# Mixed layer of a two-block transformer: a rotation moved, low-rank tiles reordered, the first output weights split during attention, two heads' logits interleaved

**Profiler page.** How to read it: one execution, slowest core, us unless ns; L and a number is a source line. 1 busy time by engine, 2 the same in 40 slices (tenths; PEclk the granted TensorE clock), 3 DMA queues, 4 the chain that set the end, 5 groups by cost and what they waited for, 6 DMA issues and landing times.

```text
span 2863.4 us, 34879 instructions
## 1 busy us (share of the span) xinstructions
PE 2761.1 (96%) x13042; PEld 2223.0 (78%) x13042; DVE 1772.7 (62%) x2698; ACT 1125.3 (39%) x1654; POOL 66.0 (2%) x38
## 2 busy tenths in 40 slices
PE   8999999899999999999999899999999999979996
PEld 6888878687788887888878687788887878768774
DVE  5566655574556556556556574556558744478886
ACT  4121232576412114222232576412125443357775
POOL 0000000000000000000000000000000000012220
PEclk9999999999999999999999999999999999989998
DMA  7222233300422322222243100422323212279995
GB/s 199 88 88 97 95 79 82 61 2 26 132 88 88 112 93 96 96 88 88 91 92 82 39 1 26 133 88 88 102 93 86 83 60 74 107 268 364 369 363 224
DMA packets 245321, 324.44 MB, mean 113 GB/s; under 512 B 68480, under 2 KB 214024, under 8 KB 232800
## 3 DMA queue, kind: packets, MB, share of 16 engines
q1 hardware_dynamic: 237872, 309.83, 33.4%
q0 software_dynamic: 5584, 11.02, 1.5%
q10 hardware_dynamic: 1760, 2.23, 0.2%
HBM read 317.28 MB, written 14.16 MB: 116 GB/s over the span
## 4 chain that ended last, share of the span: by engine, by line
PE 86%; DVE 5%; DMA 3%; issue 2%; ACT 2%; SPq 1%; DVEq 1%; ACTq 0%; POOLq 0%
PE score L950 11%; PE score L951 11%; PE score L952 11%; PE acc L1285 9%; PE acc L1003 7%; PE acc L981 5%; PE acc L982 5%; PE acc L983 5%; PE acc L1056 3%; PE score L1037 3%; PE acc L1473 3%; PE score L1473 2%; PE turn L1045 2%; DMA arena<-in_expert_w_gate 1%; DMA weights<-in_expert_w_down 1%
## 5 line engine op out<-in xcount | busy, mean ns | idle before, releaser
L2148 DVE SCALAR_TENSOR_TENSOR x_T<-acc,x_T 128x512 f32<-128x512 f32 x352 | 243.0, 690 | 404.1 <-PE acc L983 403.8
L950 PE MATMUL score<-h_hi,gate_hi 128*128 128x512 f32 x704 | 275.8, 392 | 7.8 <-DVE gate_lo L2053 7.7
L950 PE MATMUL score<-h_hi,up_hi 128*128 128x512 f32 x704 | 275.5, 391 | 0.0
L951 PE MATMUL score<-h_lo,gate_hi 128*128 128x512 f32 x704 | 275.1, 391 | 0.0
L952 PE MATMUL score<-h_hi,gate_lo 128*128 128x512 f32 x704 | 275.1, 391 | 0.0
L952 PE MATMUL score<-h_hi,up_lo 128*128 128x512 f32 x704 | 273.9, 389 | 0.0
L951 PE MATMUL score<-h_lo,up_hi 128*128 128x512 f32 x704 | 273.9, 389 | 0.0
L981 PE MATMUL acc<-hid_hi,down_hi 128*128 128x512 f32 x640 | 250.4, 391 | 2.0 <-DVE x_T L2148 1.7
L982 PE MATMUL acc<-hid_lo,down_hi 128*128 128x512 f32 x640 | 249.1, 389 | 0.0
L983 PE MATMUL acc<-hid_hi,down_lo 128*128 128x512 f32 x640 | 249.1, 389 | 0.0
L1652 ACT ACTIVATE exp_tile<-probs 128x512 f32<-128x512 f32 x88 | 50.8, 625 | 409.4 <-DVE probs L2119 409.4
(11 more groups left out here) (457 smaller groups left out, 5973.6 us busy)
## 6 DMA issues: line engine op xcount, KB each, us to landing
weights<-in_ffn_w_gate SPq DMA_DIRECT2D x44, 1024.0 KB, 5.4
weights<-in_ffn_w_up SPq DMA_DIRECT2D x44, 1024.0 KB, 5.4
weights<-in_ffn_w_down SPq DMA_DIRECT2D x44, 1024.0 KB, 5.7
arena<-in_expert_w_gate SPq DMA_DIRECT2D x32, 1024.0 KB, 6.9
arena<-in_expert_w_up SPq DMA_DIRECT2D x32, 1024.0 KB, 7.8
weights<-in_expert_w_down SPq DMA_DIRECT2D x30, 1024.0 KB, 6.7
weights<-in_w_in SPq DMA_DIRECT2D x23, 1024.0 KB, 5.5
weights<-in_w_out SPq DMA_DIRECT2D x6, 1024.0 KB, 5.1
```

What stands on the lines that cost most here:

```text
L950: mm(ps, hi[:, kc, cols], h_hi[:, kc, :], start=kc == 0, stop=False, skip_group_check=True)
L951: mm(ps, hi[:, kc, cols], h_lo[:, kc, :], start=False, stop=False, skip_group_check=True)
L2148: V.scalar_tensor_tensor(x_T[:, c, :], acc[c % 2][:, :], 0.25, x_T[:, c, :], ALU.mult, ALU.add).then_inc(acc_free[c % 2], 1)
```

**Old kernel.**

| | before |
|---|---|
| median of 3 runs | 2868.02 us |
| lowest, highest | 2866.75, 2870.11 us |
| the profiled execution | 2865.21 us |
| its span | 2863.4 us |
| TensorE matmul busy | 2761.1 us (96%) |
| VectorE busy | 1772.7 us (62%) |
| ScalarE busy | 1125.3 us (39%) |
| chain that ended last | TensorE 86%, VectorE 5%, DMA 3%, issue 2%, ScalarE 2% |

**Task.**

```python
for l in range(DEPTH):                                  # DEPTH = 2
    x = x + ffn1(rmsnorm(x))
    h = rmsnorm(x)
    cq, ckv, k_rope, nq, k_cmp, v_cmp, k_sel, v_sel, k_win, v_win, g, sq, sk, sv = split(h @ w_in[l])
    q = rmsnorm(cq) @ w_uq        # 6 heads x (64 + 32 rotated); 256 -> 576
    kv = rmsnorm(ckv) @ w_ukv     # 6 heads x (64 keys + 64 values); 128 -> 768
    o_mla = mla_attention(q, kv, rope(k_rope))                     # 6 heads
    o_nsa = nsa_attention(rope(nq), rope(k_cmp), ...)              # 6 heads: compressed,
                                                                   # selected, window keys
    o_sb = stick_breaking(sq, sk, sv)                              # 4 heads
    x = x + concat(o_mla, o_nsa, o_sb) @ w_out[l]                  # 1024 x 1024
    x = x + ffn2(rmsnorm(x))
# then a second block: gMLP, sliding-window attention, mixture of experts
```

**Change tried.** Four things are edited: `nq2`'s rotation goes from behind `vsw` 1 to behind `sk` 1; the low-rank tiles get another order (`ur` 1 comes sixth in place of third, key and value tiles mixed between); `split_out(0)` and `split_out(1)` are called inside the loop over attention units, after units 32 and 64, in ScalarE's and VectorE's programs, and TensorE waits for the attention outputs' low parts one chunk at a time; the logits of heads 0 and 1 (partitions 0 to 63 and 64 to 127) are issued alternately, tile by tile.

```diff
@@ MIX
-    + [("sv", 0, 9, "act"), ("sv", 1, 9, "act"), ("ur", 0, 12, "dve"), ("un", 0, 12, "act"), ("ur", 1, 12, "dve")]
-    + [("un", 1, 12, "act"), ("un", 2, 12, "act"), ("kn", 0, 13, "act"), ("kn", 1, 13, "act"), ("kn", 2, 13, "act")]
-    + [("mv", 0, 13, "act"), ("mv", 1, 13, "act"), ("mv", 2, 13, "act"), ("mv", 3, 13, "act")]
+    + [("sv", 0, 9, "act"), ("sv", 1, 9, "act"), ("ur", 0, 12, "dve"), ("un", 0, 12, "act"), ("un", 1, 12, "act")]
+    + [("kn", 0, 13, "act"), ("un", 2, 12, "act"), ("ur", 1, 12, "dve"), ("mv", 0, 13, "act"), ("kn", 1, 13, "act")]
+    + [("mv", 1, 13, "act"), ("kn", 2, 13, "act"), ("mv", 2, 13, "act"), ("mv", 3, 13, "act")]
@@
-ROPE_AFTER = {("vc", 0): "kc", ("ks", 0): "nq0", ("vsw", 0): "nq1", ("vsw", 1): "nq2", ("sq", 0): "kr", ("sq", 1): "ks",
+SPLIT_AT = {32: 0, 64: 1}
+ROPE_AFTER = {("vc", 0): "kc", ("ks", 0): "nq0", ("vsw", 0): "nq1", ("sk", 1): "nq2", ("sq", 0): "kr", ("sq", 1): "ks",
               ("sk", 0): "kw"}
@@ TensorE, mix
-                def remaining(h):
-                    r, c = slice((h % 2) * HD, (h % 2) * HD + HD), h // 2
-                    if h >= 2:
-                        pe.wait_ge(a_exp, at(l, SB_HEADS, h - 1))
+                def remaining(*heads):
+                    for h in heads:
+                        if h >= 2:
+                            pe.wait_ge(a_exp, at(l, SB_HEADS, h - 1))
                     for j in range(TB):
                         b, o = SB_PLACE[j]
-                        m = mm(sb_bank[h % 2][b][:, o:o + S - j * P], sk_T[r, c, j * P:(j + 1) * P],
-                               sq_T[r, c, j * P:S], start=j != 3, stop=True, skip_group_check=True)
-                    m.then_inc(z_full, 1)
+                        for h in heads:
+                            r, c = slice((h % 2) * HD, (h % 2) * HD + HD), h // 2
+                            m = mm(sb_bank[h % 2][b][:, o:o + S - j * P], sk_T[r, c, j * P:(j + 1) * P],
+                                   sq_T[r, c, j * P:S], start=j != 3, stop=True, skip_group_check=True)
+                            if j == TB - 1:
+                                m.then_inc(z_full, 1)
@@ out_first
-                    if c == 0:
-                        pe.wait_ge(o_split, at(l, 6, 6))
...
                     for kc in range(6):
+                        if c == 0:
+                            pe.wait_ge(o_split, at(l, 6, kc + 1))
@@
-                remaining(0)
-                remaining(1)
+                remaining(0, 1)
@@ ScalarE, attend, at the end of the loop over units
+                    if n in SPLIT_AT:
+                        split_out(SPLIT_AT[n])
@@ ScalarE, mix
-                split_out(0)
                 logs(0)
-                split_out(1)
                 logs(1)
```

More of the change, by code:

```diff
@@ L1660, in slices, with attend @@
                 split_weights(l, ph, 2, NSL - 1, tile=ph)
-            def attend(l, per, u0, n_units, info, fr, fbase, head0, dest, sink):
+            def attend(l, per, u0, n_units, info, fr, fbase, head0, dest, sink, split_out):
                 def exps(n):
@@ L1760, in mix @@
                         fn(gates_e[:, :, :], gates[:, :, :], ACT.Exp, scale=-1.0).then_inc(gate_exp, 1)
-                attend(l, NU, 0, NU, unit_info, l, BM, T_LIN, o_T, False)
                 def split_out(j):
@@ L1768, in split_out @@
                     fn(out_hi[j % 2][:, :], slot[ld % 3][:, 0:1536], ACT.Copy).then_inc(out_hi_ready, 1)
+                attend(l, NU, 0, NU, unit_info, l, BM, T_LIN, o_T, False, split_out)
                 def logs(h):
@@ L2191, in slices, with attend @@
                 down(NSL - 1, True)
-            def attend(l, per, u0, n_units, info, sink):
+            def attend(l, per, u0, n_units, info, sink, split_out):
                 def maxima(n):
@@ L2351, in mix, with split_out @@
                                       ).then_inc(rope_ready, 1)
-                attend(l, NU, 0, NU, unit_info, False)
+                def split_out(j):
+                    dve.wait_ge(out_hi_ready, at(l, 4, j + 1))
+                    V.tensor_tensor(out_lo[P_LOAD[j] % 3][:, :], slot[P_LOAD[j] % 3][:, 0:1536], out_hi[j % 2][:, :],
+                                    ALU.subtract).then_inc(out_split, 1)
+                attend(l, NU, 0, NU, unit_info, False, split_out)
                 def strictly(m_op):
```

**Outcome.** Change in run time: +0.25%.

| | before | after |
|---|---|---|
| median | 2866.88 us (12 runs, 2860.36 to 2870.11) | 2871.72 us (12 runs, 2867.84 to 2878.02) |
| ratio after / before | | 1.0025, 95% interval 1.0015 to 1.0036 |
| the profiled execution | 2865.21 us | 2868.16 us |
| its span | 2863.4 us | 2866.3 us |
| TensorE matmul busy | 2761.1 us | 2756.1 us |

The change made the kernel slower by 4.8 us, a difference small beside the total and clear of its interval. TensorE is busy for less time and yet the span is longer, so it stands idle more.

The account below looks back on a forecast made before the run. TensorE was taken to bound the mixed layer almost everywhere, so only its gaps count. Terms: -6.2 - 2.4 - 1.3 - 2 + 7.2 = -4.7 us, giving 2863.3 us, range 2855 to 2869.

Parts of the forecast that it names:

- a bubble of some 3.2 us, of which I expect about 1.8 us to reach TensorE: Splits inside attention: VectorE waits 1.47 us for ScalarE, then works 1.76 us; four times, 7.2 us lost.
- The strongest way to the other side: Whole 3.2 us bubble reaches TensorE four times, 12.8 us; reorder and interleaving bring nothing, only 7.5 us against it: 2873 us.
- The rotation's new place: Window-key tile: TensorE's 3.1 us wait per layer for VectorE's emptying after nq2's rotation all comes back, 6.2 us in total.
- The order of the low-rank tiles: Putting ur 1 later removes its 3.0 us wait per layer; ScalarE then limits, so 1.2 per layer back, 2.4 total.
- The first term: End of attention: TensorE's 0.64 us idle per layer for the output weights' low part goes with early splits, 1.3 us total.
- The second: End of attention: interleaved logits of two heads may overlap their matmuls; 16 records take 4.0 us, 1 us per layer gained, 2 total.

**Why the prediction was wrong.**

It forecast 2863.3 us, 4.7 us under the 2868.0 us known for before; the kernel took 2871.7 us, 4.8 us over the 2866.9 us measured for before beside it, and outside the range of 2855 to 2869.

**The main cause of the measured outcome: the first two splits of the output weights, placed inside attention, cost 19.7 us, more than all the rest of the change brings.** With them alone on the kernel before, the kernel took 2887.6 us against 2866.7; with them alone put back behind attention and everything else of the change kept, it took 2852.1 us. The two runs bracket the cause from both sides.

**The step that failed: "a bubble of some 3.2 us, of which I expect about 1.8 us to reach TensorE", 7.2 us in four times.** This was the price set for a split inside attention, where VectorE waits for ScalarE's half and then does its own; it measured 19.7 us. Two things were wrong in it. First, the hole: it was assumed that TensorE's work ahead would cover nearly half. But VectorE arrives at the split earlier than ScalarE (2.47 us of idle time before its 1.76 us at the first split of a layer, 1.82 us at the second), so it stays away from the pipeline for 4.2 and 3.6 us, not 3.2, and TensorE idles 3.2 and 2.9 us, 12.2 us in all. Second, the clock: behind each hole the granted clock was 0.50 for some 3.4 us, another 1.7 us each, about 7 us in all; the prediction had no term for it. Of the remaining 0.7 us, 0.4 are longer waits for ScalarE's copies of the transposed tiles (10.1 us over the span in place of 9.7). With TensorE given useless matmuls in the holes, the clock stayed at 1.00 and the attention stages became 5.8 us shorter although TensorE had more to do; that shows the second part, and leaves 3.5 us per split for the hole and the added matmuls. The strongest way to the other side, the whole bubble reaching TensorE four times, 12.8 us, was right about the idle time and still 6.9 us too small for want of the clock's term. That its 2873 us came near the measured 2871.7 is luck: it also had the rest of the change bring only 7.5 us, and with the splits put back behind attention the rest brought 14.6.

**That the two splits depend on each other at one point was the larger part of the price.** With VectorE's half four units behind ScalarE's, the same instructions inside attention cost 7.3 us in place of 19.6 over before, and the kernel took 2857.2 us. That is 1.8 us per split, what had been predicted for the whole: the estimate fits two separate interruptions, not one that waits for the other. The half was also moved to other units of the pipeline, and no run separates the two.

**The rotation's new place: forecast 6.2 us, measured 8.0 us in its stage.** The mechanism was right. The wait fell from 3.10 to 0.52 us per layer (5.2 us, not 6.2), and another 1.4 us per layer came back because the first matmuls after the old wait ran at half clock: in the trace of before their starts are about 0.43 us apart for the first seven, then 0.23. A row of its timeline and one of its view by windows (columns as in the view of the changed kernel: length, busy time of TensorE, its weight load, VectorE, ScalarE and GpSimd, granted clock, DMA) show it, and could have been read before predicting:

```profile
469.33 0.76 PE L1003 MATMUL acc<-mix_h_hi,mix_w_hi 128*128 128x512 f32 x1 [3.10 <-DVE arena L2306]
```

```profile
470.00:471.00 1.00, 1.00 (x4) 0.81 (x3) 1.00 (x1) 0.42 (x1) 0.00 (x0) 0.50 1.20 205
```

With the rotation alone moved the kernel took 2858.3 us against 2864.3, 6.0 us less: its stage gave the 8.0 us, and the low-rank stage lost 3.6.

**The order of the low-rank tiles: forecast 2.4 us, measured 0.3 us between the two traces.** The 3.05 us wait for `ur` 1 went, but ten waits of 0.5 to 1.7 us, five per layer, for ScalarE's and VectorE's emptying took its place: the longest, 1.69 us, is ScalarE waiting 2.17 us for VectorE's compression before its tanh, in front of `ur` 1. That wait was foreseen and under-sized: 1.8 of the 3.0 us per layer were counted as staying, and the new waits come to 4.3 us per layer. The order does have a second use: with the rotation moved and the old order kept, the single wait of 3.06 us was followed by a half clock, and the stage took 23.6 and 22.7 us, against 21.2 with the new order. So together with the rotation it is worth 3.9 us by the traces. That this comes of splitting one long wait into short ones fits them and is not shown: there is one trace per kernel, and behind the same wait in the trace of before the clock did not fall.

**The end of attention: forecast 1.3 + 2 = 3.3 us, measured 4.6 us.** The first term, the wait for the low part, was right: with the early splits alone on the kernel before, the stage was 0.7 us shorter per layer. The second was too small: the matmuls of the two heads, on partitions 0 to 63 and 64 to 127, begin in pairs within 0.01 us, and 16 records take 2.4 in place of 4.0 us, 1.6 us per layer where 1 had been counted. The Trainium skill ("TensorEngine Tiling (Array Packing)", section "Theoretical Speedup") gives up to 2x for a contraction of at most 64; the measured 4.0 / 2.4 = 1.7 agrees. But 1.3 us are lost again between output projection and next layer (why, no run shows), and the gain needs the early split: with the splits behind attention TensorE waited 2.2 us for the low part and the stage took 4.6 us as before.

**What is open.** The first block's stages say +8.1 us for the change and the medians +4.8. With the splits put back, the time up to the end of the second mixed layer says -8.7 us and the medians -14.6. The difference lies mostly behind that layer, in the first block's last feed-forward part and the second block, whose code no kernel here altered: in the traces this part takes 1050.6 us before, 1047.1 after, 1046.2 with the splits back, 1051.4 with the splits alone. Its stretches at low clock differ: the trace of before has one from 2319 to 2326 us, 3.4 us of full-speed time, with TensorE recorded as busy throughout. The three traces of kernels with the old order of tiles and the old logits (before, the splits alone, the rotation alone) have such a stretch between 2315 and 2347 us, and the four with the new ones have none. That speaks for the timing of the earlier work and against chance, but with one trace per kernel it does not show it.

**What to carry to other kernels.**

Work put into a tightly coupled pipeline of three engines is priced by how long the pipeline's other engines are kept from the next unit, not by its duration: put each engine's share at a different unit, so that none waits for another's share. Price an idle TensorE stretch of about 3 us at its length and, by these traces, mostly 1.7 and sometimes 3.4 us more, and look for rows at 0.50 behind every wait; breaking such a wait into several short ones may be worth something even where the sum of waits stays. Judge the parts of a bundled change one by one: here one part cost about 20 us and hid that all the others together are a gain.

**What the runs showed of the hardware.**

- In the mixed layers of the seven traces TensorE idled 18 times for 2.9 to 3.2 us in one wait. Behind 15 of these the granted clock was 0.50 for a while: 13 times for 1.7 us of full-speed time, and twice for 3.4 (the low-rank stage with the rotation alone moved, rows above, and the third split with the splits alone).
- The same wait does not always bring it: 3.05 us of idle TensorE in the low-rank stage left the clock at 1.00 in both layers of the trace of before, and 3.06 us were followed by 0.50 with the rotation alone moved.
- The clock also fell in the second block where TensorE was recorded as busy all the time (view by windows, trace of before; columns as above). Around the fall, at 2319.0 us, it ran small matmuls (the weights are 8 by 128 and 128 by 64 elements):

```profile
2315.00:2320.00 5.00, 5.00 (x46) 3.14 (x44) 1.38 (x2) 1.94 (x4) 0.00 (x0) 0.90 0.47 162
2320.00:2325.00 5.00, 5.00 (x26) 2.75 (x23) 1.29 (x2) 0.00 (x0) 0.00 (x0) 0.50 0.00 0
```

```profile
2317.64 1.12 PE L1323 MATMUL acc<-bs,const 8*128 8x512 f32 x2
2318.69 1.75 PE L1327 MATMUL acc<-exp_tile,arena 128*64 128x128 f32 x16
```

- Adding 2.6 us of matmuls whose result is thrown away, four times, made the kernel 7.4 us faster than without them by the medians (2864.3 against 2871.7 us), 5.8 us of it in the attention units by the traces.
